# A two-layer token mixer on eight cores: layer 1's weights cast in its own first pass, the next x loaded earlier, the convolution copies ahead of the loads, the setup split

## The edit

The memory-to-memory casts are gone. Pass 8 now does what pass 0 does: GpSimd loads each fp32 block of layer 1 into the ring with a cast, SyncE stores it back in bf16, and passes 9 to 15 read that. The next x is issued behind the slot of `u0` in passes 0 to 7, and stays behind `v1` from pass 8 on. The copies into `X` are issued ahead of the slot's reload instead of behind it. In the setup x arrives in two halves, the slow small transfers `xh` and `wcol` go last, all weights but the first wait for x, and the position mixer's set-up sums move behind the first projections.

```diff
@@ stored, loaded @@
-        return blocks[i][0] == 0 or built(i)
+        return blocks[i][0] in (0, NTILE)
@@ pe_program @@
-        (five set-up matmuls, then) q.wait_ge(set_dve, SET_ALL)
+        q.wait_ge(set_dve, SET_NORM)
...
             in_proj(p, 'ab', 1, [2, 3])
+            if p == 0:
+                q.wait_ge(set_dve, SET_MIX)
+                (the five set-up matmuls)
@@ sp_program @@
         h.dma_start(out=xh128, in_=xT_d[:, :, 0:PRE]).then_inc(d_xh, 16)
-        h.dma_start(out=xT[0][:], in_=xT_d[:, :, PRE:PRE + T]).then_inc(d_x[0], 16)
-        h.dma_start(out=xh[:], in_=xT_d[:, :, 96:PRE]).then_inc(d_set, 16)
-        h.dma_start(out=wcol[:], in_=wcol_d).then_inc(d_set, 16)
+        h.dma_start(out=xT[0][:, 0:4, :], in_=xT_d[:, 0:4, PRE:PRE + T]).then_inc(d_xa, 16)
+        h.dma_start(out=xT[0][:, 4:8, :], in_=xT_d[:, 4:8, PRE:PRE + T]).then_inc(d_x[0], 16)
         h.dma_start(out=F16flat[:, 0:2048], in_=wsT_d).then_inc(d_set1, 16)
...
+        h.dma_start(out=xh[:], in_=xT_d[:, :, 96:PRE]).then_inc(d_set2, 16)
+        h.dma_start(out=wcol[:], in_=wcol_d).then_inc(d_set2, 16)
...
+            wp, was = blocks[i - NS] if i >= NS else (0, None)
+            if was == 'ab0':
+                shifts(wp, 0)
+            if was == 'cw0':
+                shifts(wp, 1)
             if stored(i):
                 (store the block)
             else:
                 (wait for the slot, load the block)
-            if was == 'ab0':
-                shifts(wp, 0)
-            if was == 'cw0':
-                shifts(wp, 1)
-            if was == 'v1' and wp + 1 < NP:
+            if was == ('u0' if wp < NTILE else 'v1') and wp + 1 < NP:
                 (load the next x)
@@ pool_program @@
+        def first_pass(first):
+            for i, (p, name) in enumerate(blocks):
+                if p != first or built(i):
+                    continue
+                if i == 1:
+                    q.wait_ge(d_x[0], 16)
+                (wait for the slot and its store)
+                h.dma_start(out=wring[:, i % NS, 0:n],
+                            in_=wts_d[layer(p) * NBL + BIDX[name], :, 0:n]).then_inc(d_wp[i % NS], 16)
+                if name == 'ab1' and p:
+                    xstore(p - 1)
+        first_pass(0)
+        for p in range(1, NTILE):
+            xstore(p - 1)
+            power(p)
+        first_pass(NTILE)
+        for p in range(NTILE + 1, NP):
+            xstore(p - 1)
+            power(p)
-            if p < NTILE - 1:
-                for k in range(done, min(done + 5, NBL)):
-                    h.dma_start(out=wscr_d[NSB + SIDX[name], :, 0:n],
-                                in_=wts_d[NBL + k, :, 0:n]).then_inc(d_cv[k % 4], 16)
```

More of the change, by code:

```diff
@@ L154, in build_program @@
     S = {stage: semaphore("s_" + stage) for stage in
-         EIGHT + ['v', 'bst', 'bmv', 'ep', 'pw', 'nm', 'vh', 'cl', 'ce', 'cA', 'cB', 'cwb', 'hc', 'fl',
+         EIGHT + ['st', 'v', 'bst', 'bmv', 'ep', 'pw', 'nm', 'vh', 'cl', 'ce', 'cA', 'cB', 'cwb', 'hc', 'fl',
                   'nsq', 'nA', 'nB', 'nln', 'nex', 'nh']}
@@ L158, in build_program @@
     set_dve = semaphore("set_dve")
-    set_pe = semaphore("set_pe")
     d_set = semaphore("d_set")
     d_set1 = semaphore("d_set1")
+    d_set2 = semaphore("d_set2")
+    d_set3 = semaphore("d_set3")
     d_re = semaphore("d_re")
@@ L164, in build_program @@
     d_xh = semaphore("d_xh")
+    d_xa = semaphore("d_xa")
     d_p = semaphore("d_p")
@@ L169, in build_program @@
     d_sb = [semaphore("d_sb%d" % i) for i in range(NS)]
-    d_cv = [semaphore("d_cv%d" % i) for i in range(4)]
     d_X = semaphore("d_X")
@@ L200, in at_head @@
     def at_head(p, hf):
-        return 20 + 2 * (p - 1 - (1 if p > NTILE else 0)) + hf + 1
+        return 4 + 2 * (p - 1 - (1 if p > NTILE else 0)) + hf + 1
     norms = [('ah', 0), ('a', 0)]
@@ L248, in taken @@
             return S[stage], at_n(c, p)
+        if kind == 'ms':
+            return S['st'], 4 * c + 4 if c < 4 else 17
         if kind == 'v':
@@ L260, in stored @@
     def stored(i):
-        return blocks[i][0] == 0 or built(i)
+        return blocks[i][0] in (0, NTILE)
     def loaded(i):
[L266 to L269, removed]
+        first = blocks[i][0] in (0, NTILE)
+        n = sum(1 for k in range(i % NS, i + 1, NS) if (blocks[k][0] in (0, NTILE)) == first and not built(k))
+        return (d_wp if first else d_w)[i % NS], 16 * n
     def store_value(i):
@@ L307, in build_program @@
     xh128 = x1flat[:, 0:1024].rearrange("p (k t) -> p k t", k=8)
-    gvh = x1flat[:, 1024:2048]
+    zrflat = zr[:].rearrange("p a t -> p (a t)")
+    gvh = zrflat[:, 1024:2048]
+    Bvflat = Bv[:].rearrange("p a t -> p (a t)")
     vhath = Bh[1][:].rearrange("p a t -> p (a t)")[:, 0:1024]
@@ L355, in gate_free @@
         return S[GATE_USED[was[0]]], at(GATE_USED[was[0]], was[1], was[2])
-    SET_ALL = 17
+    SET_NORM, SET_FIRST, SET_MIX = 6, 13, 16
     def pe_program(h):
@@ L571, in pe_program @@
             in_proj(p, 'ab', 1, [2, 3])
+            if p == 0:
+                q.wait_ge(set_dve, SET_MIX)
+                for i in range(4):
+                    l, hf = i // 2, i % 2
+                    w = wsT[:] if l == 0 else Bvflat[:, 0:1024].rearrange("p (a b) -> p a b", a=8)
+                    bk = open_group('ms', 0, i)
+                    h.matmul(bk[:, :], lhsT=ones_bf[:], rhs=w[:, hf * 4:(hf + 1) * 4, :].rearrange("p a b -> p (a b)"),
+                             start=True, stop=True).then_inc(ps_full, 1)
+                bk = open_group('ms', 0, 4)
+                h.matmul(bk[:, 0:16], lhsT=j128_bf[:], rhs=cbh[:], start=True, stop=False)
+                h.matmul(bk[:, 0:16], lhsT=j128_bf[:], rhs=cbl[:], start=False, stop=True).then_inc(ps_full, 1)
             in_proj(p, 'u', 0, range(4))
             in_proj(p, 'u', 1, range(4))
+            if p == 0:
+                q.wait_ge(S['hc'], 4)
             if p == NTILE:
@@ L821, in act_program @@
         dev = F16[:, 7, :]
-        q.wait_ge(set_dve, SET_ALL)
-        q.wait_ge(d_set, 16 * 4)
         q.wait_ge(d_xh, 16)
         squares('ah', 0, range(8), xh128, Bv, 128)
+        q.wait_ge(d_xa, 16)
+        squares('a', 0, range(4), xt(0), By, T)
         q.wait_ge(d_x[0], 16)
-        squares('a', 0, range(8), xt(0), By, T)
+        squares('a', 0, range(4, 8), xt(0), By, T)
+        q.wait_ge(set_dve, SET_FIRST)
         norm_hi('ah', 0, hiloh[:, 0, :], 128)
@@ L854, in act_program @@
                 q.wait_ge(S['mg'], at('mg', p - 1, 7, parts('mg', p - 1) - 1))
+            else:
+                q.wait_ge(S['st'], 17)
+                q.wait_ge(d_set3, 16 * 3)
             for hf in range(2):
@@ L1028, in dve_program @@
             setup(h.memset(t, v))
[L1029 to L1035, removed]
+        q.wait_ge(d_set, 16 * 2)
+        mats = tmp[:, 0, 0:NMAT]
+        assert setup(h.tensor_copy(out=rows_bf[:], in_=mats[:, M_ROWS:M_ROWS + 128])) == SET_NORM
         setup(h.tensor_scalar(out=hbin[:], in0=consts[:, C_BIN:C_BIN + 128], scalar1=0.5, scalar2=None,
                               op0=ALU.mult))
+        setup(h.tensor_copy(out=centre_bf[:], in_=mats[:, M_CENTRE:M_CENTRE + 128]))
+        setup(h.tensor_copy(out=eye[:], in_=mats[:, M_EYE:M_EYE + 32]))
         cbsrc = consts[:, C_CB:C_CB + 16]
@@ L1041, in dve_program @@
         setup(h.tensor_tensor(out=cbl[:], in0=cbsrc, in1=cbf[:], op=ALU.subtract))
[L1042 to L1068, removed]
+        assert setup(h.memset(hglu[:].rearrange("p b c -> p (b c)"), 0.0)) == SET_FIRST
         norm_lo('ah', 0, hiloh[:, 0, :], hiloh[:, 1, :], 128)
@@ L1075, in dve_program, with setup_sums @@
         flag(0, 0)
+        wst = F16flat[:, 0:2048].rearrange("p (g i) -> p g i", i=128)
+        bsr = F16flat[:, 2048:4096].rearrange("p (g i) -> p g i", i=128)
+        q.wait_ge(d_set1, 16 * 3)
+        setup(h.memset(wst[64:128, :, 0:64], 0.0))
+        setup(h.tensor_copy(out=wsT[:], in_=wst[:, 0:8, :]))
+        assert setup(h.tensor_copy(out=Bvflat[:, 0:1024], in_=F16flat[:, 1024:2048])) == SET_MIX
+        for l in range(2):
+            dst = bvr[:] if l == 0 else Bvflat[:, 1024:2048]
+            hi = Bvflat[:, 2048:3072]
+            src = zrflat[:, l * 1024:(l + 1) * 1024]
+            h.tensor_copy(out=hi, in_=src).then_inc(S['hc'], 1)
+            q.wait_ge(S['hc'], 2 * l + 1)
+            h.scalar_tensor_tensor(out=dst, in0=hi, scalar=consts[:, C_MASK:C_MASK + 1], in1=src,
+                                   op0=ALU.mult, op1=ALU.add).then_inc(S['hc'], 1)
+            q.wait_ge(S['hc'], 2 * l + 2)
+        def setup_sums():
+            for i in range(4):
+                l, hf = i // 2, i % 2
+                q.wait_ge(ps_full, full('ms', 0, i))
+                for gg in range(4):
+                    g = hf * 4 + gg
+                    dst = Ct[:, g, :] if l == 0 else bsr[:, 8 + g, :]
+                    h.scalar_tensor_tensor(out=dst, in0=ps('ms', 0, i)[:, gg * 128:(gg + 1) * 128],
```

(88 more changed lines are left out.)

## What the kernel has to compute

```python
def reference(x, p, ...):            # x: 4 x 8192 x 1024, two layers
    for i in range(DEPTH):
        h = _rmsnorm(x, norm_g[i])
        u, v, za, ab, ab_gate, zb, g_a, g_b = split(h @ w_in[i] + b_in[i])
        y_a = gelu(u) * (ws[i] mixed over 128 positions of layernorm(gelu(v)) + bs) * silu(za)
        y_b = silu(groupnorm(causal_conv31(ab * sigmoid(ab_gate)) + conv_b)) * silu(zb)
        merged = sigmoid(g_a) * (y_a @ w_pa[i]) + sigmoid(g_b) * (y_b @ w_pb[i])
        x = x + merged @ w_out[i]
        x = x + sigmoid(_rmsnorm(x, ple_norm_g[i]) @ w_ple_gate[i]) * (p[i] @ w_ple[i])
    return _rmsnorm(x, final_g)
```

## Where the time went without the edit

| what | us |
| --- | --- |
| time, median of three runs | 3648.38 |
| time of the profiled execution | 3661.58 |
| its span, core 7 | 3660.1 |
| TensorE busy | 3206.2 (88%) |
| first projection starts | 83.7 |
| from one store of x to the next, layer 0, mean of 7: (2001.2 - 411.5) / 7 | 227.1 |
| from one store of the output to the next, layer 1, mean of 6: (3460.7 - 2252.6) / 6 | 201.4 |
| load of x in layer 0, median from issue to landing | 56.6 |
| the same of layer 1 | 13.4 |
| in 0 to 400 us: GpSimd's queue, 25.97 MB, share of the 16 DMA engines | 41.2% |
| in 0 to 400 us: SyncE's queue, 47.57 MB, share of the 16 DMA engines | 38.9% |
| TensorE waits for X in 84 to 420 us (pass 0), in 420 to 1640, and in 1640 to 3660 | 27.6, 15.8, 63.9 (longest 29.6) |

### Profiler output for the unedited kernel

One profiled execution on the slowest core, in us unless ns is written; L12 is line 12 of the kernel. 1 busy time (PEld: TensorE's weight loads), 2 busy tenths in 40 slices (PEclk: granted clock), 3 DMA queues, 4 the chain that ended last, 5 costly groups with the idle time before them and its releaser, 6 DMA issues.

```text
span 3660.1 us, 55129 instructions; the slowest of 8 cores (3611.7 to 3660.1 us)
## 1 busy us (share of the span) xinstructions
PE 3206.2 (88%) x19211; PEld 1437.2 (39%) x19211; DVE 1384.5 (38%) x2373; ACT 1578.7 (43%) x2427; POOL 68.3 (2%) x103
## 2 busy tenths in 40 slices
PE   1859959879599597999999969999999999999996
PEld 0424424334244243344444434444444444444442
DVE  2233324324233242334444334444434344344434
ACT  1333334253244332545363525546454545455452
POOL 0000000000000000000000000000000000000000
PEclk9979979989799798999999989999999999999998
DMA  6977884966857858565655357566575747575652
GB/s 174 192 181 186 223 162 144 200 167 195 161 154 211 166 174 178 172 211 161 202 186 190 120 160 219 152 192 177 179 200 156 210 147 223 151 215 165 192 163 77
DMA packets 174618, 648.37 MB, mean 177 GB/s; under 512 B 18192, under 2 KB 89104, under 8 KB 116880
## 3 DMA queue, kind: packets, MB, share of 16 engines
q1 hardware_dynamic: 156384, 555.69, 50.1%
q0 software_dynamic: 17968, 89.15, 14.0%
HBM read 564.84 MB, written 90.18 MB: 179 GB/s over the span
## 4 chain that ended last, share of the span: by engine, by line
PE 76%; SPq 6%; another core or an unknown queue 6%; DMA 6%; ACT 2%; DVE 2%; issue 2%; DVEq 0%; ACTq 0%; POOL 0%; POOLq 0%
PE ps L402 50%; PE ps L413 9%; PE ps L457 7%; PE ps L502 6%; SPq L1216 5%; DMA X<-hglu 4%; PE ps L657 1%; PE ps L468 1%; SPq L1223 1%; ACT By L672 1%; PE ps L438 1%; DMA xT<-xT 1%; DMA wring<-wts 1%; ACT Bv L738 0%
## 5 line engine op out<-in xcount | busy, mean ns | idle before, releaser
L402 PE MATMUL ps<-Bh,wring 128*128 128x512 bf16 x7680 | 1718.9, 381 | 35.0 <-DVE tmp L1121 12.9
L402 PEld LDWEIGHTS ps<-Bh,wring 128*128 128x128 bf16 x7680 | 742.4, 98 | 931.0 <-issue 69.4
L457 PE MATMUL ps<-X,wring 128*32 128x512 bf16 (+1 forms) x4352 | 274.3, 405 | 107.5 <-DMA X<-hglu 107.3
L402 PE MATMUL ps<-Bu,wring 128*128 128x512 bf16 x1536 | 349.2, 382 | 1.0 <-DVE zh L990 1.0
L672 ACT ACTIVATE By<-xT 128x512 bf16<-128x512 f32 x320 | 195.0, 627 | 280.9 <-DVE xT L1162 262.4
L715 ACT ACTIVATE gate<-ps,hbin 128x512 f32<-128x512 f32 x256 | 174.4, 682 | 242.0 <-PE ps L402 241.7
L981 DVE SCALAR_TENSOR_TENSOR hilo<-hilo,consts_sb,F 128x512 bf16<-128x512 bf16 x32 | 24.0, 751 | 576.3 <-ACT hilo L807 576.3
L738 ACT ACTIVATE Bv<-ps,consts_sb 128x512 bf16<-128x512 f32 x128 | 88.4, 691 | 332.1 <-DMA xT<-xT 249.9
L502 PE MATMUL ps<-wring,Bh 128*128 128x512 bf16 x1024 | 226.6, 379 | 0.0
L402 PEld LDWEIGHTS ps<-Bu,wring 128*128 128x128 bf16 x1536 | 147.6, 98 | 181.0 <-issue 11.0
L457 PEld LDWEIGHTS ps<-X,wring 128*32 128x32 bf16 x4352 | 122.7, 104 | 240.2 <-issue 169.6
(11 more groups left out here) (173 smaller groups left out, 2912.7 us busy)
## 6 DMA issues: line engine op xcount, KB each, us to landing
wring<-wscr SPq DMA_DIRECT2D x388, 1024.0 KB, 6.0
X<-hglu SPq DMA_DIRECT2D x480, 135.0 KB, 6.3
wscr<-wring SPq DMA_DIRECT2D x28, 1024.0 KB, 9.5
wring<-wts POOLq DMA_DIRECT2D x24, 1024.0 KB, 13.6
wscr<-wts POOLq DMA_DIRECT2D x24, 1024.0 KB, 33.6
xT<-xT SPq DMA_DIRECT2D x8, 2048.0 KB, 56.6
x<-xT POOLq DMA_DIRECT2D x8, 2048.0 KB, 14.4
xT<-x SPq DMA_DIRECT2D x8, 2048.0 KB, 13.4
```

The costliest lines, as they stand in the source:

```text
L402: ins = h.matmul(bk[:, :n], lhsT=wv[:, kc, m * 128:(m + 1) * 128], rhs=rhs, start=(kc == 0), stop=(kc == 7))
L457: ins = h.matmul(bk[32 * t:32 * t + 32, :n], lhsT=cw[:, c % 4, m, t, :], rhs=X[:, t, c % 4, o:o + n], start=(m == 0), stop=(m == 7), tile_ ...
```

## Forecast, written ahead of the run

Memory-to-memory casts were taken to bound layer 0, TensorE layer 1. Terms of 180 + 35 + 40 off and 65 + 45 on make 145 less, a little lost to smaller waits: 3515 us, range 3460 to 3580.

## Timing with the edit

The kernel now needs 3.9% less time.

The changed kernel took 3505.07 us (median of four runs, 3502.58 to 3508.35), against 3650.29 us of the kernel before on the same chip: a ratio of 0.9607, 95% interval 0.9588 to 0.9626. That is 145 us less; the forecast of 3515 was 133 less than 3648. Now and then the cores of one die run at a lower clock, whatever the kernel; the ratios leave such runs out, and one profile further down is read from the cores of the other die.

The account below looks back on a forecast made before the run.

Parts of the forecast that it names:

- 12 us given back for smaller waits: Whole kernel: a little of the summed 145 us saving is lost to smaller waits, giving 3515 us.
- Layer 0, 180 off: Passes of layer 0, 227.1 us each against 201.4 in layer 1: without casts and with x issued earlier, 180 us off.
- The start, 35 off: Start of pass 0: first projection near 40 us, not 83.7, but DMA engines already 80% busy; some 35 us off.
- The X copies, 40 off, about 3 us each: Copies into X ahead of a 1 MB load land some 3 us sooner, about 40 of 107.3 us of waits off.
- gt1's reload behind 16 copies, 65 on: First half: 16 copies delay the reload gt1 needs; a new wait of 4 to 5 us a pass, 65 on.
- Pass 8, 45 on: Pass 8 takes on 24 cast loads and their stores in a pass that lasted about 236 us; 45 us on.
- the 280 us of transfers: Pass 8: cast loads of about 6.6 us and stores of about 3.3 us, some 280 us of transfers.

## Afterwards

### Why the prediction was right, and where its terms missed

The forecast was 3515 us in a range of 3460 to 3580: terms that add up to 145 us less, and 12 us given back for smaller waits, for which no row was named. Measured were 3505 us, 145 less. The direction, the size and most of the mechanism held. That the terms alone hit the number is in part luck: four of the five missed by 7 to 20 us, some one way and some the other.

The main cause of the gain is that layer 1's weights are no longer cast from memory to memory during passes 1 to 5. With the casts alone taken out of the old kernel, it took 3472 us instead of 3650 (ratio 0.951): 178 us, more than the whole change brought. The prediction's term of 180 us was that.

- *Layer 0, 180 off, "without casts and with x issued earlier"*: the size held (181.4 us over passes 1 to 7 in the two traces), and casts were named as the cause, but half of the reason was idle. The changed kernel with x issued late again took 3501 us, no more than its 3505. And with the casts kept, issuing x earlier brought only 61 us: x then landed in 13.9 us instead of 59.0, but the casts, issued 2.7 us behind x before, now held up weight reloads, 38 us for 1 MB. The cost goes with the casts and falls on whatever is in flight. It is seen in the old profile as well, where the prediction did not look. The Trainium skill, "DMA: Bandwidth & Descriptors", section "Queues, rings and completion order", has each DMA engine take turns among its queues by whole packets. The old kernel's trace agrees: in 700 to 740 us, with casts and x in flight, GpSimd's queue and SyncE's moved 192 packets each, but the casts' took 94.2% of the engines' time and SyncE's 5.5%. A packet of the casts held an engine 3.1 us (0.942 x 40 x 16 / 192), one of SyncE's 0.18. The load of x took 59.0 us where it takes 13.2 without casts (medians): the difference is 46 us, and for 46 us five casts hold the engines.
- *The start, 35 off*: 28.4 us measured. The first projection began at 36.8 us instead of 83.7, as forecast, and 18.5 of those 47 us were lost again by the end of pass 0. The prediction laid all of the loss to transfers, and this step was wrong in part. A part was an order in SyncE's stream: the 16 X copies held it from 72.9 to 107.2 us, the store of a setup result waited behind them, and TensorE stood 22.8 us. With those stores moved ahead of the copies that wait was 4.6 us, but only 9 us of time were gained, and waits for fp32 weights grew by 9. The parts of the new set-up (x in halves, the small transfers last, the sums moved) were not tried one by one.
- *The X copies, 40 off, about 3 us each*: the 3 us held (the median copy landed in 3.2 us, 6.3 before), and the total was too small. 14 waits went, 50 us. With only the second half's copies ahead of their reload, a pass of layer 1 took 195.7 us, where the old kernel's cores took 198.5 to 201.9 (median 199.9): 4.2 us a pass, some 60 in all. On top of the waits comes a lower clock behind them. After a wait of 3.31 us the granted clock was 0.68 for the next 5 us, and the first 64 matmuls took 5.32 us instead of 3.64.
- *gt1's reload behind 16 copies, 65 on*: the mechanism held, and the size nearly: 66.0 us in 14 waits on the slowest core, 50 to 66 on all eight. Putting the copies back behind the reload left 10.1 us of them and took about 55 us off the changed kernel. The two placements nearly cancelled: six passes of layer 1 took 1208.1 us before and 1208.0 after on the slowest cores (5.4 us more by the medians of eight), though one of them helped by some 4 us a pass and the other cost some 5.
- *Pass 8, 45 on*: the stretch from the last store of x to the first of the output grew by 61 us on the slowest cores, by 53 by the medians of eight. With the cast loads and stores of pass 8 taken out it shrank by 48 by the medians, and the time by 42 to 48 us. The size was close, but the 280 us of transfers behind it were not worked out in full: 24 x (6.6 + 3.3) is 238, and the rest was not listed. The reason given, more transfers than the pass has time for, is what the rows show: the DMA share of the stretch rose from 0.50 to 0.87, TensorE waited 22.7 us for fp32 blocks and 12.6 for squares of an x that took 24.5 us to land, and its granted clock fell from a mean of 0.93 to 0.85.

The change is thus 178 us of removed casts, of which about 50 are paid back in pass 8, 28 us gained at the start, and two placements of the X copies of which the one that costs (first half) slightly outweighs the one that gains (second half), by about 1 us a pass.

### What to carry to other kernels

A transfer in the background is paid by whatever shares the DMA engines with it: compare packets and share of time by queue, and cost it by the time it holds the engines, not by the bytes it writes; moving its victim earlier only picked another victim here. When one ordered issue stream serves both far and near needs, put the near one first: the same reordering gained some 4 us a pass where its data was awaited next and lost some 5 where the reload was. Compare a stretch on all cores before a few microseconds of it are explained: here the slowest cores alone gave 61 us where the medians gave 53. A pass whose time did not change may hold two changes that cancel.

### What the runs showed of the hardware

- A cast of 2 MB fp32 to 1 MB bf16 from memory to memory held all 16 DMA engines about 9 us (46 us for five). Cast loads into the ring, 10.63 MB written in 1900 to 2050 us of the changed kernel at 43.2% of the engines, come to 0.432 x 150 / 10.63 = 6.1 us a MB; SyncE's plain transfers there, 19.14 MB at 37.9%, to 3.0. The cast loads read twice what they write, so by the MB read both come to about 3 us.
- Two queues with work waiting moved equal numbers of packets (192 and 192 in 40 us; 192 and 191 on another core), and unequal packets made unequal shares: 22 KB written in 3.1 us for a packet of the casts, 2 KB in 0.18 us for one of SyncE's.
- Issuing takes longer when the DMA engines are busy: 16 X copies took SyncE 11 us in a pass of layer 1, and 34 us in pass 0 of the changed kernel (72.9 to 107.2), where one issue alone stood 16.5 us and the DMA engines were full (a share of 1.02, as the profile counts it, in 37 to 110 us).
- In the long wait of the kernel before, TensorE's granted clock was 0.50 of full speed (1.2 GHz) from 720 to 760 us, when it had done nothing from about 716 to 748. Short waits cost clock too: it was 0.68 in the 5 us behind a wait of 3.31 us and 0.50 in the 5 us behind one of 5.54. Over six passes of layer 1 the kernel with such waits was busy 9 to 10 us longer for the same matmuls than the one without.
